# Step sizes of a state-space mixer computed with the weights held still, their chain moved ahead, and the group norms moved behind the chunk loop

## What was changed

The 24 step-size products are replaced by 16 reduced-precision products with the 16-column weights, split into a high and a low part, as the held weights and the rows (high and low) moving; they come after unit 13 of the 16 xbc units, so two units follow them. ScalarE copies the 32 x 272 result, and three products with a selection matrix sum the two halves and turn them. ScalarE's softplus operations stand ahead of its silus, and TensorE's transposes wait for the silus by twos. The taps of both engines are handed out in other counts. Group norms 0 and 1 move on VectorE and ScalarE from turns 5 to 7 to the end of the loop and behind it, and the layer norm's sum comes ahead of the first output unit.

```diff
...
+CORE_TAPS = (4, 4, 4, 4, 4, 5, 5, 5, 6, 3)
+CORE_TAPS_V = (4, 4, 4, 4, 4, 4, 4, 2, 0)
+TAPS_V = (6, 8, 12, 7)
...
         vec = tensor(P0, "vec", [128, NVEC])
+        MASK = tensor(P0, "MASK", [128, 3, 128], BF16)
+        SELW = tensor(P0, "SELW", [128, 16])
         WDT = tensor(P0, "WDT", [128, 8, 16])
-        META = tensor(P0, "META", [128, 8, 16])
-        MASK = tensor(P0, "MASK", [128, 3, 128], BF16)
+        P0a = stack()
+        META = tensor(P0a, "META", [128, 8, 16])
+        P0a.close()
+        WDTP = tensor(P0, "WDTP", [128, 8, 2, 16], F32R)
         right = stack()
...
         STEP = plain2[:, 2176:2368].rearrange("p (c a b) -> p c a b", c=2, b=32)
+        DTS = plain2[0:32, 2920:3192]
         CS = plain2[:, 2368:2496].bitcast(BF16)
...
                 h_unit(U_XB + m, ps[in2_bank(m)][:, 0:272], C272)
+                if m == 13:
+                    e.wait_ge(s["wd_l"], 1)
+                    for k in range(8):
+                        for x in (XH, XL):
+                            t = e.matmul(ps[4][0:32, 0:272], WDTP[:, k, :, :], x[:, k, :], start=k == 0 and x is XH,
+                                         stop=k == 7 and x is XL)
+                    t.then_inc(s["dt_mm"], 1)
...
-            e.wait_ge(s["xb"], 9)
+            e.wait_ge(s["dts"], 1)
+            e.wait_ge(s["sel"], 2)
             for i, at in enumerate((0, 16, 144)):
-                for k in range(8):
-                    t = e.matmul(ps[4][:, i * 16:i * 16 + 16], T2[:, k, at:at + 128], WDT[:, k, :], start=k == 0,
-                                 stop=k == 7)
+                t = e.matmul(ps[4][:, 288 + i * 16:304 + i * 16], DTS[:, at:at + 128], SELW[0:32, :], start=True, stop=True)
             t.then_inc(s["dt_mm"], 1)
-            tap(18)
+            tap(14)
             e.wait_ge(s["dt_v"], 3)
...
             e.wait_ge(s["xb"], 16)
-            e.wait_ge(s["xs"], 8)
             for c, (at, n) in enumerate(chunk):
                 for hf in range(2):
+                    e.wait_ge(s["xs"], 2 * hf + 2)
                     b = xt_bank(n_t)
...
                 e.wait_ge(s[XT_FREE[n_t][0]], XT_FREE[n_t][1])
+                e.wait_ge(s["xs"], 6)
                 for g in range(4):
...
                     t.then_inc(s["st_mm"], 1)
+            tap(CORE_TAPS[0])
...
                 if n == 0:
-                    e.wait_ge(s["sel"], 2)
+                    e.wait_ge(s["sel"], 3)
+                    e.wait_ge(s["xs"], 8)
                     e.wait_ge(s["cs"], 5)
...
                     core_a(n)
-                tap(6)
+                tap(CORE_TAPS[1 + n])
                 if n >= 1:
             mixed = mixed_units()
+            layer_mean()
             next(mixed)
-            layer_mean()
             next(mixed)
...
+            e.activation(WDTP[:, :, 0, :], WDT[:, :, :], ACT.Copy).then_inc(s["wd_h"], 1)
...
                 e.activation(XB[:, m, 3:275], ps[in2_bank(m)][:, 0:272], ACT.Copy).then_inc(s["xb"], 1)
+                if m == 14:
+                    e.wait_ge(s["dt_mm"], 1)
+                    e.activation(DTS, ps[4][0:32, 0:272], ACT.Copy).then_inc(s["dts"], 1)
                 if m % 2:
...
+            e.wait_ge(s["dt_v"], 1)
+            e.activation(DA, DT, ACT.Abs).then_inc(s["dt_a"], 1)
+            e.wait_ge(s["dt_a"], 1)
+            e.activation(DX, DA, ACT.Exp, scale=-1.0).then_inc(s["dt_a"], 1)
+            e.activation(AN[:, 0:16], V("alog", 0, 16), ACT.Exp).then_inc(s["dt_a"], 1)
+            e.wait_ge(s["dt_a"], 2)
+            e.activation(DA, DX, ACT.Ln, bias=one_col).then_inc(s["dt_a"], 1)
             for i in range(0, 16, 2):
...
-            e.wait_ge(s["dt_v"], 1)
-            e.activation(DA, DT, ACT.Abs).then_inc(s["dt_a"], 1)
-            e.wait_ge(s["dt_a"], 1)
-            e.activation(DX, DA, ACT.Exp, scale=-1.0).then_inc(s["dt_a"], 1)
-            e.wait_ge(s["dt_a"], 2)
-            e.activation(DA, DX, ACT.Ln, bias=one_col).then_inc(s["dt_a"], 1)
-            e.activation(AN[:, 0:16], V("alog", 0, 16), ACT.Exp).then_inc(s["dt_a"], 1)
             e.wait_ge(s["dc_mm"], 1)
...
                     hi_to(U_OS + 3)
-                if n == 5:
+                if n == 7:
                     group_root(0)
                     group_root(1)
-                if n in (6, 7):
-                    group_high(n - 6)
-                if n == 7:
                     conv_out(6, 31)
                     conv_out(7, 31)
+                    group_high(0)
                 if n == 8:
...
-            group_high(2)
+            group_high(1)
             for c in range(0, 8, 2):
             hi_to(U_OS + 4)
+            group_high(2)
             group_root(3)
...
             e.tensor_tensor(SEL[0:96, :], ident16[0:96, 0:16], ident16[0:96, 32:48], ALU.add).then_inc(s["sel"], 1)
+            e.tensor_tensor(SELW[0:32, :], ident[0:32, 0:16], ident[0:32, 16:32], ALU.add).then_inc(s["sel"], 1)
+            e.wait_ge(s["wd_h"], 1)
+            e.tensor_tensor(WDTP[:, :, 1, :], WDT[:, :, :], WDTP[:, :, 0, :], ALU.subtract).then_inc(s["wd_l"], 1)
             e.wait_ge(s["sel"], 1)
...
+            row3 = lambda a: a.rearrange("p (a b) -> p a b", a=1).broadcast_to([128, 3, 16])
...
                 lo_to(U_XB + m + 3)
+                if m == 15:
+                    e.wait_ge(s["dt_mm"], 2)
+                    e.tensor_tensor(t3(DT), t3(ps[4][:, 288:336]), row3(V("dtb", 0, 16)), ALU.add).then_inc(s["dt_v"], 1)
                 if m % 2:
...
-            row3 = lambda a: a.rearrange("p (a b) -> p a b", a=1).broadcast_to([128, 3, 16])
-            e.wait_ge(s["dt_mm"], 1)
-            e.tensor_tensor(t3(DT), t3(ps[4][:, 0:48]), row3(V("dtb", 0, 16)), ALU.add).then_inc(s["dt_v"], 1)
-            some_taps(18)
-            e.wait_ge(s["dt_a"], 3)
+            some_taps(TAPS_V[0])
+            e.wait_ge(s["dt_a"], 4)
             e.scalar_tensor_tensor(DT, DT, 0.0, DA, ALU.max, ALU.add).then_inc(s["dt_v"], 1)
             e.wait_ge(s["dt_v"], 2)
-            e.wait_ge(s["dt_a"], 4)
-            some_taps(3)
             e.scalar_tensor_tensor(t3(DX), t3(DT), -1.0, row3(AN[:, 0:16]), ALU.mult,
                           .broadcast_to([128, 2, 3, 16])).then_inc(s["dt_v"], 1)
-            some_taps(4)
+            some_taps(TAPS_V[1])
...
             e.tensor_tensor(CS[64:96, :], CSR[64:96, :], CSM[64:96, :], ALU.subtract).then_inc(s["cs"], 1)
-            e.wait_ge(s["xs"], 8)
             for c in range(3):
...
                     some_taps(2)
+            some_taps(TAPS_V[2])
             for hf in range(2):
...
                 e.tensor_tensor(dst, ps[st_bank[2 + hf]][:, :], dst, ALU.add).then_inc(s["st_v"], 1)
+            some_taps(TAPS_V[3])
...
                                     .broadcast_to([128, 4, 128]), ALU.mult).then_inc(s["cmm"], 1)
-                some_taps(2)
+                some_taps(CORE_TAPS_V[n] // 2)
                 if n >= 1:
...
                                     ALU.mult).then_inc(s["cy"], 1)
-                some_taps(2)
+                some_taps(CORE_TAPS_V[n] // 2)
                 if n == 2:
                     lo_to(U_OS + 3)
-                if n == 5:
-                    group_norm(0)
-                if n == 6:
-                    group_low(0)
-                    group_norm(1)
                 if n == 7:
-                    group_low(1)
                     for _ in convs:
-            group_norm(2)
+                if n == 7:
+                    group_norm(0)
+            group_low(0)
+            group_norm(1)
+            group_low(1)
             e.wait_ge(s["ln_mm"], 1)
                                        ALU.add).then_inc(s["ln_v"], 1)
+            lo_to(U_OS + 4)
+            group_norm(2)
             group_low(2)
-            lo_to(U_OS + 4)
             group_norm(3)
```

More of the change, by code:

```diff
@@ L61 @@
         "wo yg yn xa f_relu f_sq f_hi f_lo zr tmeta pads sg gp xb xi xc xs z_out diag cp sel "
-        "dt_mm dt_v dt_a dc_mm dc_a xt_mm xdt bm_mm bm xde cs_mm cs st_mm st_a st_v "
+        "wd_h wd_l dts dt_mm dt_v dt_a dc_mm dc_a xt_mm xdt bm_mm bm xde cs_mm cs st_mm st_a st_v "
         "ln_mm ln_v ln_n ln_s yc_h yc_l h2 "
```

## The computation

```python
proj = u @ w_in[l]
z, xbc, dt_raw, conf_in = split(proj)            # 1024, 2048, 16, 2048 columns
xbc = silu(causal_depthwise_conv(xbc, conv_w, conv_b))      # 4 taps
dt = softplus(dt_raw + dt_bias)                  # the step sizes, 16 heads
a_neg = -exp(a_log)
# chunks of 128 rows, 4 groups of 4 heads:
#   a_cs = cumsum(dt * a_neg); lmat = exp(segsum(dt * a_neg))
#   y = (C B^T * lmat) (x dt) + C prev exp(a_cs)
y = (y + d_skip * x) * silu(z)
yg = y.reshape(..., 4 groups, 256)
y_ssd = yg * rsqrt(mean(yg * yg) + eps) * norm_w             # the group norms
h = causal_depthwise_conv(a * sigmoid(g), conv_w, conv_b)    # 31 taps
y_conf = silu(layer_norm(h))
h = h + concat(y_ssd, y_conf) @ w_out[l]
```

## The kernel as it stood

| | before |
|---|---|
| median of 3 runs, us | 1453.47 (1450.08 to 1454.19) |
| the profiled execution, us | 1444.98 |
| its span in the trace, us | 1443.2 |
| TensorE busy (share of span), us | 1387.6 (96%) |
| VectorE busy, us | 1068.3 (74%) |
| ScalarE busy, us | 736.5 (51%) |
| chain that ended last, share on TensorE / VectorE / ScalarE | 89% / 6% / 3% |
| mean granted TensorE clock | 0.985 |

### Profiler output for the unedited kernel

One profiled execution on the slowest core, in us unless ns is written; L12 is line 12 of the kernel. 1 busy time (PEld: TensorE's weight loads), 2 busy tenths in 40 slices (PEclk: granted clock), 3 DMA queues, 4 the chain that ended last, 5 costly groups with the idle time before them and its releaser, 6 DMA issues.

```text
span 1443.2 us, 25283 instructions
## 1 busy us (share of the span) xinstructions
PE 1387.6 (96%) x10496; PEld 1274.4 (88%) x10496; DVE 1068.3 (74%) x1748; ACT 736.5 (51%) x1072; POOL 3.3 (0%) x9
## 2 busy tenths in 40 slices
PE   6999799997999998999999999999999999999997
PEld 6977799997999877999999999999987777888886
DVE  7754766446799869687999986888879888555554
ACT  6754655444556755676444445443444444444443
POOL 0000000000000000000000000000000000000000
PEclk9999899998999999999999999999999999999999
DMA  7423365663555100555665555555555555556663
GB/s 262 155 79 103 103 192 188 193 194 111 175 176 156 50 16 15 190 176 162 178 192 187 171 197 173 164 168 163 165 163 171 162 166 172 182 185 203 189 189 103
DMA packets 63618, 228.60 MB, mean 158 GB/s; under 512 B 7312, under 2 KB 8208, under 8 KB 63376
## 3 DMA queue, kind: packets, MB, share of 16 engines
q1 hardware_dynamic: 63072, 226.25, 50.2%
q10 hardware_dynamic: 432, 0.74, 0.1%
HBM read 225.91 MB, written 1.05 MB: 157 GB/s over the span
## 4 chain that ended last, share of the span: by engine, by line
PE 89%; DVE 6%; ACT 3%; issue 1%; DMA 0%; DVEq 0%; ACTq 0%
PE ps L316 17%; PE ps L318 17%; PE ps L317 17%; PE ps L907 9%; PE ps L909 8%; PE ps L908 8%; PE ps L629 3%; PE ps L871 2%; DVE W L1422 1%; DVE RSI L1428 1%; PE ps L366 1%; ACT W L944 1%; PE ps L368 1%; PE ps L512 1%; PE ps L374 1%
## 5 line engine op out<-in xcount | busy, mean ns | idle before, releaser
L1422 DVE TENSOR_TENSOR W<-raw,W 128x1024 fp32r<-128x1024 f32 x423 | 515.1, 1222 | 272.8 <-ACT W L944 272.2
L944 ACT ACTIVATE W<-raw 128x1024 fp32r<-128x1024 f32 x423 | 446.2, 1057 | 393.7 <-PE ps L909 208.4
L316 PE MATMUL ps<-XH,W 128*128 128x256 f32 (+1 forms) x1552 | 442.0, 285 | 1.8 <-DVE hid L1871 0.7
L317 PE MATMUL ps<-XL,W 128*128 128x256 f32 (+1 forms) x1552 | 439.4, 283 | 0.0
L318 PE MATMUL ps<-XH,W 128*128 128x256 f32 (+1 forms) x1552 | 437.1, 282 | 0.0
L316 PEld LDWEIGHTS ps<-XH,W 128*128 128x128 f32 x1552 | 291.5, 188 | 3.7 <-issue 1.8
L318 PEld LDWEIGHTS ps<-XH,W 128*128 128x128 f32 x1552 | 293.6, 189 | 0.0
L317 PEld LDWEIGHTS ps<-XL,W 128*128 128x128 f32 x1552 | 292.1, 188 | 0.0
L907 PE MATMUL ps<-W,HH 128*128 128x512 f32 x512 | 205.8, 402 | 0.8 <-ACT hid L1387 0.8
L909 PE MATMUL ps<-W,HL 128*128 128x512 f32 x512 | 203.1, 397 | 0.0
L908 PE MATMUL ps<-W,HH 128*128 128x512 f32 x512 | 203.0, 397 | 0.0
(11 more groups left out here) (338 smaller groups left out, 1977.6 us busy)
## 6 DMA issues: line engine op xcount, KB each, us to landing
raw<-in_w_dn SPq DMA_DIRECT2D x128, 512.0 KB, 3.6
raw<-in_w_up SPq DMA_DIRECT2D x128, 512.0 KB, 3.6
raw<-in_w_ff SPq DMA_DIRECT2D x64, 512.0 KB, 4.0
raw<-in_w_in SPq DMA_DIRECT2D x57, 512.0 KB, 3.7
raw<-in_w_out SPq DMA_DIRECT2D x24, 512.0 KB, 3.6
raw<-in_w_q SPq DMA_DIRECT2D x16, 512.0 KB, 3.7
raw<-in_w_kv SPq DMA_DIRECT2D x4, 512.0 KB, 3.5
plain1a<-in_memT SPq DMA_DIRECT2D x1, 1024.0 KB, 10.7
```

Source lines behind the costliest of these rows:

```text
L316: e.matmul(out, wh, xh, start=first, stop=False, skip_group_check=shared)
L317: e.matmul(out, wh, xl, start=False, stop=False, skip_group_check=shared)
L944: e.activation(W[:, u % NSLOT, 0, :], raw[:, u % NRAW, :], ACT.Copy).then_inc(s["hi"], 1)
L1422: e.tensor_tensor(W[:, u % NSLOT, 1, :], raw[:, u % NRAW, :], W[:, u % NSLOT, 0, :], ALU.subtract).then_inc(s["lo"], 1)
```

## Expected

The prediction took TensorE, busy 96% of the span, to bound the kernel nearly everywhere, with two waits for VectorE in the mixer. Its terms 4.4 + 1.4 + 6.1 - 1.5 gave 10.4 us less, 1443 us, range 1437 to 1450.

## On the chip

The edit hardly moved the run time (-0.48%).

| | before | after |
|---|---|---|
| median, us | 1450.27 (1447.40 to 1454.19, 5 runs) | 1441.88 (1440.79 to 1446.14, 5 runs) |
| the profiled execution, us | 1444.98 | 1440.79 |
| its span in the trace, us | 1443.2 | 1439.0 |
| mean granted TensorE clock | 0.985 | 0.993 |

The ratio of the runs is 0.9952, with a 95% interval of 0.9931 to 0.9973: the kernel is 4 to 10 us faster, 8.4 us by the medians. The profiled execution of before was one of its quickest, so the two traces differ by 4.2 us only. That of the changed kernel was its quickest too, but by less.

A forecast was written before the change was run, and what follows sets the result against it.

The forecast's parts named there:

- Step sizes: Step-size products in the mixer: 6.87 us become 16 products of 2.1 us and three small ones of about 0.4, 4.4 off.
- the slow taps behind them: TensorE's 18 taps behind the old step sizes, 0.53 us each against 0.43 later: 1 to 1.8 us less if narrow products slowed them.
- The 6.1 us wait in the last turns: TensorE waiting for VectorE in the loop's last turns: most of 6.1 us goes as two norms and turn 7's ten taps leave.
- The 2.2 us ahead of the loop: TensorE's wait for VectorE ahead of the loop: stays about as long, 12 VectorE taps coming in but earlier step sizes giving time.
- Given back behind the loop: The two norms return as about 6 us of VectorE work behind the loop, under the output units: 1 to 2 us lost.

## Looking back

### Why the prediction was right, and where it was not

**The outcome.** Forecast: 10.4 us less, 1443 us, between 1437 and 1450. Measured: 1441.88 us, 8.4 us below the kernel before. The direction and the time held, the time in part by luck, as three errors cancelled: the mixer gained 12.6 us and not 10.4, a shift in memory that was not in the forecast took back about 6 us elsewhere, and the 1453.47 us that I subtracted from, the median of three runs, stood 3 us above the 1450.27 us of five. The two traces put the account at 12.6 us gained in the mixer and 8.4 us lost outside it, 4.2 us in all; the medians, at 8.4 us, lie higher because the profiled execution of before was one of its quickest.

**The main cause.** Two parts carry the gain. The step sizes as 16 products with held weights, and their earlier chain, took 7.3 us off the mixer's stretch (215.3 to 208.1 us). The new counts of convolution taps took 6.5 us more (208.1 to 201.6 us; by the medians 1449.80 against 1442.47 us). The move of the group norms, with the layer norm's sum ahead of the first output unit, gave back 1.1 us (201.6 to 202.7 us; 1442.47 against 1444.02 us, which alone would be within the spread).

**Step sizes: right, and one effect more.** I said that 6.87 us of products become 2.1 us and about 0.4 us, some 4.4 us less, and that the slow taps behind them win 1 to 1.8 us. The products took 1.98 us and, with the selection matrix, 0.77 us, so 4.1 us less, and the 18 taps, with their count kept, 7.97 us instead of 9.58, so 1.6 us less. Before, the granted clock was 1.00 up to 476 us, fell within the products whose moving operand has 16 columns (472.9 to 479.8 us), and was 0.50 from 478 to 482 us, though TensorE counts as busy throughout; in the changed kernel it is 1.00 there. 0.50 is the 1.2 GHz level. The rest of the 7.3 us lies in the first turn of the loop, which I had not counted: behind the 2.2 us wait ahead of the loop, its first ten products and six taps took 4.99 us before, at a clock of 0.59, and 3.32 us with the new step sizes, at 1.00, so 1.7 us less. That the clock falls there comes with the old step sizes, as their three traces show; why it falls 34 us behind them is open.

**The 6.1 us wait in the last turns: right that it goes, wrong why.** I named two causes, the two norms inside the loop (3 us each) and ten taps in turn 7, and put the stress on the norms. With both norms put back into the loop the wait was 1.9 us, and the stretch from the last z unit to the layer norm's subtraction was no longer than with them moved. With the tap counts put back as well the wait was 6.1 us again. What TensorE waits for is VectorE's whole backlog, and eight taps at 0.4 to 0.48 us each, done ahead of the loop where VectorE had idle time (busy 5.0 of 10 us in 500 to 510 us before, 9.2 after), clear 3 to 4 us of it, about as much as the wait shrank by. TensorE's own taps spread over all turns, three to six in each rather than six and then none, leave it something to do in the late turns; that the even spread adds its share fits, but it was not run apart from VectorE's counts.

**The 2.2 us ahead of the loop: wrong, at little gain.** I expected this wait of TensorE for VectorE to stay. It fell to 0.6 us, and with the tap counts put back it was 2.2 us again: four of TensorE's taps now stand just in front of it. They come from the 18 taps behind the step sizes, 14 of which are left, and there 0.8 and 0.5 us of new waits appeared, which are absent with the counts put back. So of the 1.6 us about 0.3 remain.

**Given back behind the loop: right in size, but it bought less than it cost.** I allowed 1 to 2 us for the two norms behind the loop. From the end of the last turn's products to the layer norm's subtraction it took 587.85 - 559.50 = 28.4 us before and 582.14 - 552.08 = 30.1 us after, 1.7 us more. But with the norms put back in the loop, tap counts as changed, this part took 27.5 us, and the loop was only 1.5 us longer, for the wait of 1.9 us: the move took out 1.5 us and put in 2.6. Behind the loop TensorE's output units then waited 2.1 us for the low halves of weights, which VectorE makes between its norms. Work moved along one engine's own serial run did not leave it here.

**What the forecast lacked: the place of tensors.** The diff adds 576 bytes of small tensors ahead of the large ones. I read those lines as bookkeeping. With 64 unused bytes alone in the kernel before, the time went from 1450.39 to 1458.68 us. With the new 64-byte selection matrix kept in a tensor that was there already, so that the shift is 512 bytes, the changed kernel took 1437.97 us instead of 1444.02. So the shift of 576 bytes cost the change about 6 us, and without it the change is worth 11 us (1449.27 to 1437.97). Most of it is the first block's feed-forward stage, 188.8 us before, 193.9 after, 189.7 with the 512-byte shift.

### What to carry to other kernels

When VectorE's backlog makes TensorE wait at the end of a loop, first spread the filler work to where each engine idles, with the norms or other fixed work left in place; here the counts were worth 6.5 us and the move nothing. Where the moving side of a product is narrow, try it turned round, so that the narrow matrix is held and the wide one moves: here it saved 4.1 us of products and 3.3 us by the clock of what follows. Where the medians of two kernels lie within their spread, compare the traces between two marks behind the part that varies: here, in two kernels traced twice, the stretch came back to a tenth of a us while the spans differed by 2.1 and 4.6 us. A fall of the clock inside the marks still shows in such a stretch and has to be looked for. And treat any new small allocation as a change to everything behind it: compare the number of products in a fully busy stretch of untouched code before you credit or blame the edit.

### What the hardware showed that I had not expected

The pace of 256-column products changed with the place of the moving operands, F1H and F1L in the first block's feed-forward stage. In 40 us that TensorE spends wholly on them at a granted clock of 1.00:

| start of F1H and F1L, remainder on division by 256 | kernels | products in 40 us |
|---|---|---|
| 64 | before; changed, shifted 512 bytes | 355; 356 |
| 192 | before + 128 bytes; changed + 64 bytes | 342; 342 |
| 128 | before + 64 bytes; changed, shifted 576 bytes | 336; 336 |

The effect shows in the last output units too, whose moving operands lie behind the same tensors; granted clock 1.00 in each. Before, after, and with the 512-byte shift:

```profile
600.00:610.00 10.00, 10.00 (x91) 10.00 (x90) 5.82 (x6) 4.24 (x4) 0.00 (x0) 1.00 0.65 188
```

```profile
600.00:610.00 10.00, 10.00 (x86) 10.00 (x85) 5.30 (x6) 5.79 (x10) 0.00 (x0) 1.00 0.57 165
```

```profile
600.00:610.00 10.00, 10.00 (x90) 9.99 (x88) 5.87 (x8) 5.96 (x11) 0.00 (x0) 1.00 0.62 185
```

But the rule has an exception there. The kernel before with 128 unused bytes and the changed kernel with 64 have the same remainder, 192, and the same pace in the table, and in this stretch the first ran at the quick pace and the second did not:

```profile
600.00:610.00 10.00, 10.00 (x91) 10.00 (x90) 5.44 (x6) 3.42 (x4) 0.00 (x0) 1.00 0.78 252
```

```profile
600.00:610.00 10.00, 10.00 (x87) 10.00 (x87) 6.29 (x6) 3.37 (x4) 0.00 (x0) 1.00 0.67 202
```

So the remainder on division by 256 sorts the six kernels of the table, and it foretold one of them, but it does not decide everywhere. Nor is 256 shown as the period: each pair in the table lies 512 bytes apart, so the remainder on division by 512 sorts them as well, and no kernel had a shift of 256. Three remainders were tried, no more. The weights W keep the remainder 128 in all of them, which is that of the slowest moving operands of the table, so an encounter between the weight load and the moving operand would fit as well as a property of the place alone. That was not tried. The Trainium skill (TensorE: Matmul & The Clock Gate, "Step-by-step: what each phase is for") says that loading the next tile's weights takes no read bandwidth from the running matmul; these runs neither confirm nor refute that, since W was never moved.
